# A fourth slot for the high parts of streamed weights, and expert passes without loops, in a two-layer encoder trunk

## The edit

ScalarE gets a fourth slot for high parts and works three units ahead, VectorE stays at three slots and two units ahead and now waits for its own slot. The loops of the expert passes and of the dense gated block are written out on every engine, and the branches at the end of a pass are decided when the program is built. The passes for overfull experts, which do not run on this input, keep their loops.

```diff
+HIGHS = 4
 AHEAD = 2
+HI_AHEAD = 3
...
-        w_hi = sb("w_hi", [P, SPLIT, UNIT], F32R)
+        w_hi = sb("w_hi", [P, HIGHS, UNIT], F32R)
...
-        def hi_unit(k):
-            return w_hi[:, k % SPLIT, :]
+        def hi_unit(k, turn=0):
+            return w_hi[:, (RAW * turn + k if isinstance(turn, int) else k) % HIGHS, :]
...
             act.wait_ge(landed[k % RAW], 16 * turn + 16 * (k // RAW + 1))
+            if not isinstance(turn, int) and k < DENSE + HIGHS:
+                act.wait_ge(unit_done, RAW * turn + DENSE)
+            elif not isinstance(turn, int) or RAW * turn + k >= HIGHS:
+                act.wait_ge(unit_done, RAW * turn + k - HIGHS + 1)
+            act.activation(hi_unit(k, turn), raw[:, k % RAW, :], ACT.Copy).then_inc(hi_done, 1)
+
+        def split_lo(dve, k, turn=0):
+
+            dve.wait_ge(hi_done, RAW * turn + k + 1)
             if k >= SPLIT:
-                act.wait_ge(unit_done, RAW * turn + k - SPLIT + 1)
-            act.activation(hi_unit(k), raw[:, k % RAW, :], ACT.Copy).then_inc(hi_done, 1)
-
-        def split_lo(dve, k, turn=0):
-
-            dve.wait_ge(hi_done, RAW * turn + k + 1)
-            dve.tensor_tensor(lo_unit(k), raw[:, k % RAW, :], hi_unit(k).bitcast(F32),
+                dve.wait_ge(unit_done, RAW * turn + k - SPLIT + 1)
+            dve.tensor_tensor(lo_unit(k), raw[:, k % RAW, :], hi_unit(k, turn).bitcast(F32),
                               ALU.subtract).then_inc(lo_done, 1)
...
-            with sp.Fori(0, E) as e:
+            for e in range(E):
                 expert_loads(e, e)
...
             def tick(k):
-                split_hi(act, k + AHEAD)
+                split_hi(act, k + HI_AHEAD)
...
                 for k in range(PER_PASS):
-                    if k + AHEAD < PER_PASS:
-                        split_hi(act, DENSE + k + AHEAD, TURNS * p)
-                    elif not own_gather:
-                        with act.If(p < E - 1):
-                            split_hi(act, DENSE + k + AHEAD, TURNS * p)
-                        with act.Else():
-                            act.nop()
-                        act.nop()
+                    if k + HI_AHEAD < PER_PASS or not own_gather and p < E - 1:
+                        split_hi(act, DENSE + k + HI_AHEAD, TURNS * p)
...
-            with act.Fori(0, E) as e:
+            for e in range(E):
                 expert_pass(e, False, 1)
...
-                    if k + AHEAD < PER_PASS:
+                    if k + AHEAD < PER_PASS or not own_gather and p < E - 1:
                         split_lo(dve, DENSE + k + AHEAD, TURNS * p)
-                    elif not own_gather:
-                        with dve.If(p < E - 1):
-                            split_lo(dve, DENSE + k + AHEAD, TURNS * p)
-                        with dve.Else():
-                            dve.nop()
-                        dve.nop()
...
-            with dve.Fori(0, E) as e:
+            for e in range(E):
                 expert_pass(e, e, False, 1)
...
-            with pe.Fori(0, E) as e:
+            for e in range(E):
                 expert_pass(e, False, 1)
```

In the dense gated block the loops of three pairs become one plain loop over the eleven pairs on each engine, with the same operations in the same order:

```diff
-            with act.Fori(0, PAIRS // 3) as i:
-                for m in range(3):
-                    up_ticks(m, i)
-            for m in range(PAIRS // 3 * 3, PAIRS):
-                up_ticks(m)
+            for m in range(PAIRS):
+                tick(U_UP + 2 * m)
+                act.wait_ge(unit_done, U_UP + 2 * m + 1)
+                act.activation(up_s[m % 3], ps[:, 2 * (m % 3), :], ACT.Silu).then_inc(up_silu, 1)
+                tick(U_UP + 2 * m + 1)
+                act.wait_ge(up_mul, m + 1)
+                act.activation(act_hi[:, 512 * m:512 * (m + 1)], up_p[m % 3], ACT.Copy).then_inc(up_hi, 1)
```

More of the change, by code:

```diff
@@ L314, in split_hi @@
             act.wait_ge(landed[k % RAW], 16 * turn + 16 * (k // RAW + 1))
-            if k >= SPLIT:
-                act.wait_ge(unit_done, RAW * turn + k - SPLIT + 1)
-            act.activation(hi_unit(k), raw[:, k % RAW, :], ACT.Copy).then_inc(hi_done, 1)
+            if not isinstance(turn, int) and k < DENSE + HIGHS:
[3 more added lines that the diff above has]
+            act.activation(hi_unit(k, turn), raw[:, k % RAW, :], ACT.Copy).then_inc(hi_done, 1)
         def split_lo(dve, k, turn=0):
             dve.wait_ge(hi_done, RAW * turn + k + 1)
-            dve.tensor_tensor(lo_unit(k), raw[:, k % RAW, :], hi_unit(k).bitcast(F32),
+            if k >= SPLIT:
+                dve.wait_ge(unit_done, RAW * turn + k - SPLIT + 1)
+            dve.tensor_tensor(lo_unit(k), raw[:, k % RAW, :], hi_unit(k, turn).bitcast(F32),
                               ALU.subtract).then_inc(lo_done, 1)
@@ L381, in _ @@
                 load(sp, U_OUT + j, rows(w_out, 2 * j, 2))
-            with sp.Fori(0, PAIRS // 3) as i:
-                for m in range(3):
-                    load(sp, U_UP + 2 * m, cols(w1, i * 768 + 256 * m, 256), i)
-                    load(sp, U_UP + 2 * m + 1, cols(w3, i * 768 + 256 * m, 256), i)
-            for j in range(PAIRS // 3 * 3, PAIRS):
+            for j in range(PAIRS):
                 load(sp, U_UP + 2 * j, cols(w1, 256 * j, 256))
@@ L547, in _ @@
             turned_hi(0, 4)
-            split_hi(act, 1)
+            for k in range(1, HI_AHEAD):
+                split_hi(act, k)
             for k in range(N_IN):
@@ L608, in _ @@
             turned_hi(1, 4)
[L610 to L614, removed]
+            for m in range(PAIRS):
+                tick(U_UP + 2 * m)
+                act.wait_ge(unit_done, U_UP + 2 * m + 1)
                 act.activation(up_s[m % 3], ps[:, 2 * (m % 3), :], ACT.Silu).then_inc(up_silu, 1)
-                split_hi(act, k + 1 + AHEAD, i)
-                act.wait_ge(up_mul, 3 * i + m + 1)
-                act.activation(act_hi[:, bass.ds(i * 1536 + 512 * m, 512)], up_p[m % 3], ACT.Copy).then_inc(up_hi, 1)
-            with act.Fori(0, PAIRS // 3) as i:
-                for m in range(3):
-                    up_ticks(m, i)
-            for m in range(PAIRS // 3 * 3, PAIRS):
-                up_ticks(m)
+                tick(U_UP + 2 * m + 1)
+                act.wait_ge(up_mul, m + 1)
+                act.activation(act_hi[:, 512 * m:512 * (m + 1)], up_p[m % 3], ACT.Copy).then_inc(up_hi, 1)
             for j in range(N_DOWN):
@@ L716, in expert_pass @@
                 if own_gather:
-                    for k in range(AHEAD):
+                    for k in range(HI_AHEAD):
                         split_hi(act, DENSE + k, TURNS * p)
@@ L943, in _ @@
             tick(U_UP - 1)
[L945 to L950, removed]
+            for m in range(PAIRS):
+                at = slice(512 * m, 512 * (m + 1))
+                tick(U_UP + 2 * m)
+                tick(U_UP + 2 * m + 1)
+                dve.wait_ge(unit_done, U_UP + 2 * m + 2)
+                dve.wait_ge(up_silu, m + 1)
                 dve.tensor_tensor(up_p[m % 3], up_s[m % 3], ps[:, 2 * (m % 3) + 1, :], ALU.mult).then_inc(up_mul, 1)
-                dve.wait_ge(up_hi, 3 * i + m + 1)
-                dve.tensor_tensor(act_lo[:, bass.ds(i * 1536 + 512 * m, 512)], up_p[m % 3],
-                                  act_hi[:, bass.ds(i * 1536 + 512 * m, 512)].bitcast(F32),
+                dve.wait_ge(up_hi, m + 1)
+                dve.tensor_tensor(act_lo[:, at], up_p[m % 3], act_hi[:, at].bitcast(F32),
                                   ALU.subtract).then_inc(up_lo, 1)
[L957 to L961, removed]
             for j in range(N_DOWN - 1):
@@ L1343, in _ @@
             spin(2, 0)
[L1345 to L1357, removed]
+            for m in range(PAIRS):
+                if m >= 3:
+                    pe.wait_ge(up_mul, m - 2)
+                by_channel(U_UP + 2 * m, 2 * (m % 3), 0, 1 if m == 0 else None)
+                by_channel(U_UP + 2 * m + 1, 2 * (m % 3) + 1)
             pe.wait_ge(up_mul, PAIRS - 2)
@@ L1466, in expert_pass @@
                             ins = three(ps[:, 2 * (c % 2) + (k % 4) // 2, :], xg_hi[:, at], xg_lo[:, at],
-                                        hi_unit(DENSE + k)[:, wt], lo_unit(DENSE + k)[:, wt], ch == 0, ch == KD - 1)
+                                        hi_unit(DENSE + k, TURNS * p)[:, wt], lo_unit(DENSE + k)[:, wt], ch == 0, ch == KD - 1)
                         ins.then_inc(unit_done, 1)
@@ L1479, in expert_pass @@
                                 ins = three(ps[:, 6 + half, :], act_hi[:, at], act_lo[:, at],
-                                            hi_unit(DENSE + k)[:, wt], lo_unit(DENSE + k)[:, wt],
+                                            hi_unit(DENSE + k, TURNS * p)[:, wt], lo_unit(DENSE + k)[:, wt],
                                             j == 0 and r == 0, k == PER_PASS - 1 and r == 1)
```

## The computation

```python
def swiglu(h, w1, w3, w2):
    return (jax.nn.silu(h @ w1) * (h @ w3)) @ w2

def moe_swiglu(h, w_router, w1, w3, w2):
    ...
    logits = (hf @ w_router).astype(jnp.float32)
    top_val, top_idx = lax.top_k(logits, TOP_K)
    gates = jax.nn.softmax(top_val, axis=-1)
    ...
    for e in range(N_EXPERTS):
        out = out + dense_gate[:, e:e + 1] * swiglu(hf, w1[e], w3[e], w2[e])
```

## Where the time went without the edit

| what | value |
|---|---|
| median of three runs | 1500.93 us (1499.54 to 1501.54) |
| the profiled execution | 1501.52 us, span 1499.7 us |
| TensorE matmuls (PE) busy | 1454.5 us, 97% of the span |
| VectorE (DVE) busy | 1180.2 us, 79% |
| ScalarE (ACT) busy | 979.7 us, 65% |
| chain that ended last | PE 87%, ACT 4%, DVE 3%, issue 2%, POOL 2%, DMA 1% |
| splitting low parts, `w_lo` on DVE | 399 times, 2294 ns each |
| splitting high parts, `w_hi` on ACT | 399 times, 1917 ns each |
| instructions executed | 20979 |
| instruction queues, two together | 46 packets, 0.62 MB |

### Profiler output for the unedited kernel

One profiled execution on the slowest core, in us unless ns is written; L12 is line 12 of the kernel. 1 busy time (PEld: TensorE's weight loads), 2 busy tenths in 40 slices (PEclk: granted clock), 3 DMA queues, 4 the chain that ended last, 5 costly groups with the idle time before them and its releaser, 6 DMA issues.

```text
span 1499.7 us, 20979 instructions
## 1 busy us (share of the span) xinstructions
PE 1454.5 (97%) x7748; PEld 1249.1 (83%) x7749; DVE 1180.2 (79%) x948; ACT 979.7 (65%) x814; POOL 103.8 (7%) x125
## 2 busy tenths in 40 slices
PE   7999999999899999999999999999999999999997
PEld 7998999989777788788788878878878887887886
DVE  4776555437955898898899789889889978988986
ACT  5543444435883776777777677677777767767774
POOL 0411000003850000000000000000000000000000
PEclk9999999999899999999999999999999999999999
DMA  8634565563403799999899999999999999999993
GB/s 289 230 113 155 183 190 175 197 196 128 141 15 127 273 360 361 339 352 374 326 355 361 349 340 356 358 351 350 364 340 349 364 354 337 356 372 335 352 361 115
DMA packets 202976, 425.32 MB, mean 284 GB/s; under 512 B 7682, under 2 KB 52866, under 8 KB 202930
## 3 DMA queue, kind: packets, MB, share of 16 engines
q1 hardware_dynamic: 202066, 421.56, 79.3%
q0 software_dynamic: 864, 3.15, 0.6%
HBM read 423.63 MB, written 1.05 MB: 283 GB/s over the span
## 4 chain that ended last, share of the span: by engine, by line
PE 87%; ACT 4%; DVE 3%; issue 2%; POOL 2%; DMA 1%; SPq 0%; ACTq 0%; POOLq 0%; DVEq 0%
PE ps L1201 27%; PE ps L1203 26%; PE ps L1202 26%; PE ps L1432 2%; PE ps L1499 2%; DVE w_lo L322 2%; POOL work L505 2%; ACT w_hi L317 1%; ACT diag L666 1%; DMA raw<-in_ev_w_in 1%; PE ps L1259 1%; PE ps L1275 1%; ACT xs L645 1%; ACT xT_hi L712 1%; PE ps L1446 0%
## 5 line engine op out<-in xcount | busy, mean ns | idle before, releaser
L322 DVE TENSOR_TENSOR w_lo<-raw,w_hi 128x2048 fp32r<-128x2048 f32 x399 | 910.2, 2294 | 183.1 <-ACT w_hi L317 182.5
L317 ACT ACTIVATE w_hi<-raw 128x2048 fp32r<-128x2048 f32 x399 | 763.5, 1917 | 232.2 <-PE ps L1203 220.6
L1201 PE MATMUL ps<-w_hi,xT_hi 128*128 128x512 f32 (+1 forms) x960 | 373.7, 389 | 10.1 <-DVE w_lo L322 9.4
L1203 PE MATMUL ps<-w_hi,xT_lo 128*128 128x512 f32 (+1 forms) x960 | 367.8, 383 | 0.0
L1202 PE MATMUL ps<-w_lo,xT_hi 128*128 128x512 f32 (+1 forms) x960 | 367.1, 382 | 0.0
L1201 PE MATMUL ps<-w_hi,act_hi 128*128 128x512 f32 x600 | 235.9, 393 | 3.0 <-DVE act_lo L1024 1.8
L1202 PE MATMUL ps<-w_lo,act_hi 128*128 128x512 f32 x600 | 233.6, 389 | 0.0
L1203 PE MATMUL ps<-w_hi,act_lo 128*128 128x512 f32 x600 | 233.6, 389 | 0.0
L1201 PEld LDWEIGHTS ps<-w_hi,xT_hi 128*128 128x128 f32 x960 | 180.5, 188 | 46.8 <-DVE w_lo L322 12.7
L1203 PEld LDWEIGHTS ps<-w_hi,xT_lo 128*128 128x128 f32 x960 | 180.4, 188 | 36.1
L1202 PEld LDWEIGHTS ps<-w_lo,xT_hi 128*128 128x128 f32 x960 | 180.7, 188 | 33.4
(11 more groups left out here) (206 smaller groups left out, 948.9 us busy)
## 6 DMA issues: line engine op xcount, KB each, us to landing
raw<-in_od_moe_w SPq DMA_DIRECT2D x336, 1024.0 KB, 6.9
raw<-in_ev_ffn_w SPq DMA_DIRECT2D x33, 1024.0 KB, 5.2
raw<-in_ev_w_in SPq DMA_DIRECT2D x14, 1024.0 KB, 9.7
raw<-in_od_w_pw SPq DMA_DIRECT2D x12, 1024.0 KB, 5.2
raw<-in_ev_w_out SPq DMA_DIRECT2D x4, 1024.0 KB, 4.7
h<-in_x SPq DMA_DIRECT2D x2, 512.0 KB, 4.3
out<-xs SPq DMA_DIRECT2D x4, 256.0 KB, 2.0
row<-in_ev_norm_mix POOLq DMA_DIRECT2D x1, 512.0 KB, 6.7
```

Of the source, the lines that this page charges most:

```text
L317: act.activation(hi_unit(k), raw[:, k % RAW, :], ACT.Copy).then_inc(hi_done, 1)
L322: dve.tensor_tensor(lo_unit(k), raw[:, k % RAW, :], hi_unit(k).bitcast(F32), ALU.subtract).then_inc(lo_done, 1)
L1201: pe.matmul(into, a_hi, b_hi, start=start, stop=False)
L1203: return pe.matmul(into, a_lo, b_hi, start=False, stop=stop)
```

## Timing with the edit

The edit saved 0.58% of the run time.

The kernel after took 1491.8 us (median of four runs, 1489.83 to 1493.16), against 1500.28 us before; the ratio is 0.9942, with a 95% interval from 0.9924 to 0.9959. The profiled execution took 1492.69 us, its span is 1490.9 us, 8.8 us less than before.

The account below looks back on a forecast made before the run. The prediction took TensorE to bound the kernel where the change acts, losing 1.6 us at each of seven pass boundaries; 1500.9 less 11.2 gave 1489.7, so 1490 us, with a range from 1486 to 1498 us.

Parts of the forecast that it names:

- The seven boundaries were worth 1.6 us each, 11.2 us: Where one expert pass passes into the next: TensorE loses 1.6 us waiting for low parts, 11.2 us over seven, all recovered.
- Nothing would change in the middle of a pass or in the dense gated block: There the other engines wait for TensorE or its chain is unbroken; a slot more and writing out are worth nothing.
- With the load left in place and four slots, half of the gain would stay: At a pass boundary: if the table load stayed, the path would end near 994.2, leaving about 1495 us.
- The start of the kernel costs nothing: Kernel start, before the expert passes: the prediction gave no term for it, so its sum holds no cost there.
- 1490 us: Whole kernel: the forecast time, 1500.9 less 11.2 being 1489.7 us; chance 0.82 of being faster.
- The way to a slower kernel: Written-out expert passes: some 37 more code packets each hold TensorE up 0.6 us, about 1512 us; chance of slower 0.08.

## Review

### Why the prediction was right in the sum, and what it left out

The length of an expert pass with its boundary to the next, from the gather of tokens in one to that in the next, in four kernels with the passes written out, and before. "Behind the waits" means behind ScalarE's waits for the end of a pass, in front of the rounding of its result:

| | no load behind the waits | load and two small instructions behind the waits (1.6 us) | loop over one pass, load at its head (1.28 us) |
|---|---|---|---|
| three slots | 123.55 us | 125.10 us | 124.95 us (the kernel before) |
| four slots | 123.31 us | 124.50 us | - |

- **The main cause.** The change made the kernel faster since writing out the expert passes took away ScalarE's table load at the head of the loop, which stood between the end of a pass and the rounding of its result. With the passes written out and three slots, each of the seven passes was 1.40 us shorter (124.95 to 123.55), 9.8 us in all; the fourth slot took off another 0.24 us each, 1.7 us. The rounding started 1.43 us earlier after the last product of a pass: 1.29 us of that is the load, and 0.14 us is that the load itself came later at the loop's head. With a load put back behind the same waits in the three-slot kernel, the passes were 125.10 us long and the time was 1501.1 us, that of before. The two parts of the change are not independent: with such a load in place the fourth slot is worth 0.60 us a pass.
- **The seven boundaries were worth 1.6 us each, 11.2 us.** Right: they gave 11.5 us. TensorE's gap of 1.34 us was not the whole loss; the starts of its matmuls (1.49 us later than they could have been, and one slow matmul) told more, and the passes became 1.64 us shorter.
- **Nothing would change in the middle of a pass or in the dense gated block.** Right, but for the first pass, which became 0.8 us shorter (0.7 us with three slots); 0.3 us of it is a wait of TensorE for VectorE that only the kernel before has there, and the rest was not followed. In all the later passes the boundary accounts for the whole difference, and VectorE's and ScalarE's waits cost nothing.
- **With the load left in place and four slots, half of the gain would stay.** Near: with four slots and a load that delays the rounding by 1.6 us the boundary cost 1.19 us; the loop's head delayed it by 1.43 us, so some 1.0 of the 1.64 us would have been lost still. This was worked out and not run: with the passes as a loop over pairs of passes and four slots, TensorE stood still for 2.3 to 2.7 us at each head, and the load lay under that wait.
- **The start of the kernel costs nothing.** This is the step that failed, by being left out. The prediction looked at boundaries only, and took a unit further ahead to be free. Working three units ahead, ScalarE waited until 28.5 us for the fourth unit to land, ahead of the sigmoid of the first unit's product, its small exponential came 3.4 us later, and TensorE waited 3.57 us for a low part that stood behind that exponential on VectorE, where it had not waited before. The expert passes began 3.63 us later; that this is so near to 3.57 is partly chance, as stretches at the lower clock fell differently in the two profiles. With the third unit taken only after the input projection, and nothing else changed, the kernel took 1488.4 us instead of 1491.8 us. So the fourth slot and the third unit ahead gave 1.7 us in the passes and cost 3.4 us at the start: written out with three slots, the kernel took 1491.0 us, about as much as with four.
- **1490 us.** The measured 1491.8 us is near it in part by luck. The span fell by 8.8 us and not by 11.2 us: the start cost 3.6 us that the sum did not have, and the first pass (0.8 us) and the boundaries (0.3 us more than forecast) gave back 1.1 us that it did not have either.
- **The way to a slower kernel, code that arrives late (some 37 packets more at 0.6 us each), did not come.** No row gave that price of a packet, and none was paid: the instruction queues brought 94 packets and 1.28 MB, 48 packets and 0.66 MB more than before, with the DMA engines 99% busy, and TensorE had no gap in the passes. The Trainium skill's "Runtime: NRT & Kernel Launch", section "Instruction fetch mechanics", says that the next block of code is fetched while the present one runs, at a cost that is mostly hidden. For straight code the trace agrees.

### What to carry to other kernels

At a loop's head, look for a table load of ScalarE in the chain of waits: here it stood behind the loop's waits, where nothing hid it, in front of a plain copy that ran without a load once the loop was written out. Before giving an engine more work ahead, look at what stands behind that work in its order where the first transfers are still coming in; here the extra unit was free when it was taken after the input projection. When a gap on the bounding engine goes away, undo the parts of the change one by one: here the fourth slot was worth 1.7 us in the passes, and the unit further ahead that came with it cost 3.4 us at the start.

### What the runs showed of the hardware

- A loop on TensorE over 1152 matmuls and weight loads turned back without a gap; one over 2304 stood still for 2.3 to 2.7 us at each head, and that kernel's instruction queues brought 105 packets, against 94 with the passes written out and 46 with the shorter loop. The Trainium skill's "Runtime: NRT & Kernel Launch", section "Instruction fetch mechanics", gives TensorE room for 2048 instructions, and says that a taken branch to code outside the present window of two pages makes the engine wait until it is fetched. Both loops agree with the room of 2048; two of its pages are 512 instructions, and by that window the shorter loop should have waited too, which it did not: the measurement decides.
- ScalarE's table load is 1.28 us wherever it stands, but what it costs depends on which side of the wait it comes: in straight code it ran ahead of the wait and the pass grew by 0.63 us (with a small exponential of 0.2 us); at the loop's head it ran behind the wait and, with what else the head took, made the pass 1.40 us longer. The Trainium skill's "ScalarE: Activation LUTs", section "What ACT_TABLE_LOAD costs", counts 2.66 us for every switch to a different set, 1.28 us for the load and 1.38 us for a drain. The load agrees; of the drain nothing was seen (in straight code the load began 0.01 us after the rounding of a unit ahead of it ended, and ScalarE's next instruction 0.02 us after the load), and the measurement decides.
